# Making the keys and values of the second cross attention in the combine of the first mixture of experts

### What is the reference?

```python
def cross_attention(h, memn, wq, wkv, wo):
    q = (h @ wq).reshape(B, S, X_HEADS, X_HD)                 # S = 1024, 4 heads of 128
    kv = (memn @ wkv).reshape(B, M, 2, X_HEADS, X_HD)         # M = 256, D = 1024
    s = jnp.einsum('bqhd,bkhd->bhqk', q, kv[:, :, 0]).astype(F32) * (X_HD ** -0.5)
    p = jax.nn.softmax(s, axis=-1)
    o = jnp.einsum('bhqk,bkhd->bqhd', p.astype(kv.dtype), kv[:, :, 1]).reshape(B, S, X_W)
    return o @ wo

def reference(...):
    memn = rmsnorm(mem, g_mem)
    for i in range(DEPTH):                                    # DEPTH = 2
        ...                                                   # i = 0: hyena and differential attention; i = 1: window attention
        h = rmsnorm(x, c_norm[i])
        x = x + cross_attention(h, memn, c_wq[i], c_wkv[i], c_wo[i])
        h = rmsnorm(x, f_norm[i])
        x = x + hier_moe(h, ..., f_w_gate[i], f_w_up[i], f_w_down[i])   # top 2 of 32 experts
    return rmsnorm(x, g_final)
```

### What was edited?

For the second cross attention alone, the projections of keys and values leave the loop over heads. Their weights (2 MB for the keys, 2 MB for the values) are loaded on SyncE's queue at the end of the first expert loop, into buffers of expert weights: the keys' ahead of the window attention's weights, once the last large block's gate product is done; the values' behind them, once the last down product is done. TensorE makes all keys (32 matmuls of 256 columns) ahead of the combine's transposes, and the values (16 matmuls of 512 columns) in threes after each of the first six transposed blocks. ScalarE copies both over the normed memory, which nobody reads any more, ahead of the last two blocks' copies. The combine's banks are laid out anew. In the second cross attention the scores now follow directly on the queries' projection and wait for ScalarE's copy of the queries. The first cross attention is as it was.

```diff
--- before.py
+++ after.py
@@ -108,7 +108,7 @@
 
         self.ahead = {n: [stack.enter_context(nc.semaphore(f"ahead_{n}{k}")) for k in range(c)]
                       for n, c in (("spectra", 1), ("diff", 3), ("hyproj", 2), ("conv", 2), ("eout", 6), ("cross0", 6), ("cout0", 4),
-                                   ("gqa", 6), ("oout", 6), ("cross1", 6), ("cout1", 4), ("moe0", 3), ("moe1", 3))}
+                                   ("gqa", 6), ("oout", 6), ("cross1", 6), ("cout1", 4), ("moe0", 3), ("moe1", 3), ("kv", 2))}
         self.pool_dma = iter([stack.enter_context(nc.semaphore(f"pool_dma{n}")) for n in range(35)])
 
     def a(self, at, n, p0=0, p1=P):
@@ -1710,6 +1710,15 @@
         .then_inc(m.ahead[f"cross{layer}"][3 * (h % 2) + t], 16)
 
 
+KV_W = [MT0 + 4 * S, MT0]
+
+
+def load_memory_weights(m, eng, d, t):
+
+    w = d["c_wkv"][1].rearrange("(c p) n -> p c n", p=P)[:, :, t * XH * P:(t + 1) * XH * P]
+    eng.dma_start(m.a(KV_W[t], KC * XH * P).rearrange("p (c n) -> p c n", c=KC), w).then_inc(m.ahead["kv"][t], 16)
+
+
 def cross_attention(nc, m, d, layer, ahead):
 
     w0 = W0
@@ -1721,6 +1730,15 @@
     sm0 = pt0 + 2 * S
     assert sm0 + 48 <= CO_W[0]
     SCALE = 128 ** -0.5
+    made = layer == 1
+    TS = range(1) if made else range(3)
+
+    def keys(h):
+        return m.a(ME0 + h * M_LEN, M_LEN) if made else m.a(k0 + (h % 2) * M_LEN, M_LEN)
+
+    def values(h, b):
+        return m.a(ME0 + D + b * XH * P + h * P, P) if made else m.a(v0 + (h % 2) * M_LEN + b * P, P)
+
     with Phase(nc, f"cross{layer}") as ph:
         w_in = [[m.ahead[f"cross{layer}"][3 * s + t] for s in range(2)] for t in range(3)]
         qp, kp, vp, kv_ok, q_ok = ph.sem("qp"), ph.sem("kp"), ph.sem("vp"), ph.sem("kv_ok"), ph.sem("q_ok")
@@ -1730,7 +1748,7 @@
             @block.sync
             def _(sp):
                 for h in range(2, XH):
-                    for t in range(3):
+                    for t in TS:
                         sp.wait_ge((qp, kp, vp)[t], h - 1)
                         load_cross_weights(m, sp, d, layer, h, t)
                 ahead(sp)
@@ -1740,10 +1758,13 @@
                 def project(h):
                     s = h % 2
                     w = lambda t, c: w0 + ((3 * s + t) * KC + c) * P
-                    for t in range(3):
+                    for t in TS:
                         pe.wait_ge(w_in[t][s], 16 * (h // 2 + 1))
                         if h >= 1 and t == 0:
-                            pe.wait_ge(kv_ok, 2 * h)
+                            if made:
+                                pe.wait_ge(q_ok, h)
+                            else:
+                                pe.wait_ge(kv_ok, 2 * h)
                         if h >= 2 and t == 0:
                             pe.wait_ge(pt_ok, 2 * (h - 1))
                             pe.wait_ge(mixed, h - 1)
@@ -1771,19 +1792,21 @@
                 def scores(h):
                     s = h % 2
                     pe.wait_ge(q_ok, h + 1)
-                    pe.wait_ge(kv_ok, 2 * h + 1)
+                    if not made:
+                        pe.wait_ge(kv_ok, 2 * h + 1)
                     if h >= 1:
                         pe.wait_ge(exped, h)
                     for u in range(NB):
                         x = nc.tensor.matmul(m.bank(2 + u // 2, M_LEN, at=(u % 2) * M_LEN),
-                                             m.a(q0 + s * S + u * P, P), m.a(k0 + s * M_LEN, M_LEN),
+                                             m.a(q0 + s * S + u * P, P), keys(h),
                                              start=True, stop=True)
                     x.then_inc(scored, 1)
 
                 def outputs(h):
                     s = h % 2
                     pe.wait_ge(p_ok, h + 1)
-                    pe.wait_ge(kv_ok, 2 * min(h + 2, XH))
+                    if not made:
+                        pe.wait_ge(kv_ok, 2 * min(h + 2, XH))
                     pe.wait_ge(q_ok, min(h + 2, XH))
                     if h >= 1:
                         pe.wait_ge(mixed, h)
@@ -1795,7 +1818,7 @@
                     pe.wait_ge(pt_ok, 2 * h + 2)
                     for half in range(2):
                         for b in range(2):
-                            x = nc.tensor.matmul(m.bank(half), m.a(v0 + s * M_LEN + b * P, P),
+                            x = nc.tensor.matmul(m.bank(half), values(h, b),
                                                  m.a(pt0 + b * S + half * BANK, BANK),
                                                  start=(b == 0), stop=(b == 1))
                     x.then_inc(pv, 1)
@@ -1814,6 +1837,8 @@
                     s = h % 2
                     act.wait_ge(qp, h + 1)
                     nc.scalar.activation(m.a(q0 + s * S, S), m.bank(0, S), ACT.Copy).then_inc(q_ok, 1)
+                    if made:
+                        return
                     act.wait_ge(kp, h + 1)
                     nc.scalar.activation(m.a(k0 + s * M_LEN, M_LEN), m.bank(6, M_LEN),
                                          ACT.Copy).then_inc(kv_ok, 1)
@@ -2213,7 +2238,11 @@
             sp.wait_ge(downed, 2 * i + 2)
             load(2, 1, small)
         if ahead is not None:
+            sp.wait_ge(gated, trips * 2 + 1)
+            load_memory_weights(m, sp, d, 0)
             ahead(sp)
+            sp.wait_ge(downed, trips * 2 + 2)
+            load_memory_weights(m, sp, d, 1)
 
     @block.gpsimd
     def _(pool):
@@ -2462,7 +2491,8 @@
     y_in = [ph.pool_dma(m) for s in range(NS)]
     added, squared, g_in, var_ok = ph.sem("added"), ph.sem("squared"), ph.sem("g_in"), ph.sem("var_ok")
     rooted, inverted, normed = ph.sem("rooted"), ph.sem("inverted"), ph.sem("normed")
-    turned, copied, stored = ph.sem("turned"), ph.sem("copied"), ph.sem("stored")
+    turned, copied, stored, kv_ok = ph.sem("turned"), ph.sem("copied"), ph.sem("stored"), ph.sem("kv_ok")
+    TURN_BANK, K_BANK, V_BANK = (0, 4), 2, 6
 
     @block.gpsimd
     def _(pool):
@@ -2516,8 +2546,14 @@
             act.wait_ge(turned, b + 1)
             to = m.A[:, HT0 + b * P:HT0 + b * P + (KC - 1) * S + P]
             to = bass.AP(tensor=to.tensor, offset=to.offset, ap=[to.ap[0], [S, KC], [1, P]])
-            nc.scalar.activation(to, m.bank(2 * (b % 2), D).rearrange("p (c t) -> p c t", c=KC),
+            nc.scalar.activation(to, m.bank(TURN_BANK[b % 2], D).rearrange("p (c t) -> p c t", c=KC),
                                  ACT.Copy).then_inc(copied, 1)
+
+        def copy_memory():
+
+            act.wait_ge(kv_ok, 1)
+            for at, bank in ((0, K_BANK), (D, V_BANK)):
+                nc.scalar.activation(m.a(ME0 + at, D), m.bank(bank, D), ACT.Copy)
 
         for b in range(NB):
             act.wait_ge(added, 2 * b + 2)
@@ -2530,20 +2566,43 @@
             if out is None and b >= 2:
                 copy(b - 2)
         if out is None:
+            copy_memory()
             copy(NB - 2)
             copy(NB - 1)
 
     if out is None:
         @block.tensor
         def _(pe):
+            def memory_keys():
+
+                pe.wait_ge(m.ahead["kv"][0], 16)
+                for h in range(XH):
+                    for c in range(KC):
+                        nc.tensor.matmul(m.bank(K_BANK + h // 2, M_LEN, at=(h % 2) * M_LEN),
+                                         m.a(KV_W[0] + (c * XH + h) * P, P), m.a(ME0 + c * M_LEN, M_LEN),
+                                         start=(c == 0), stop=(c == KC - 1))
+
+            def memory_values(first, last):
+
+                pe.wait_ge(m.ahead["kv"][1], 16)
+                for n in range(first, last):
+                    b, c = n // KC, n % KC
+                    x = nc.tensor.matmul(m.bank(V_BANK + b), m.a(ME0 + c * M_LEN + b * P, P),
+                                         m.a(KV_W[1] + c * XH * P, XH * P), start=(c == 0), stop=(c == KC - 1))
+                if last == 2 * KC:
+                    x.then_inc(kv_ok, 1)
+
+            memory_keys()
             for b in range(NB):
                 pe.wait_ge(normed, b + 1)
                 if b >= 2:
                     pe.wait_ge(copied, b - 1)
                 for c in range(KC):
-                    x = nc.tensor.transpose(m.bank(2 * (b % 2), P, at=c * P),
+                    x = nc.tensor.transpose(m.bank(TURN_BANK[b % 2], P, at=c * P),
                                             m.a(h0 + (b % 2) * D + c * P, P), m.ident())
                 x.then_inc(turned, 1)
+                if b < 6:
+                    memory_values(3 * b, min(3 * b + 3, 2 * KC))
 
     @block.sync
     def _(sp):
@@ -2593,7 +2652,7 @@
     def cross_ahead(layer):
         def load(eng):
             for h in range(2):
-                for t in range(3):
+                for t in range(3 if layer == 0 else 1):
                     load_cross_weights(m, eng, d, layer, h, t)
         return load
```

### What did one profiled run look like?

One profiled execution on the slowest core, in us unless ns is written; L12 is line 12 of the kernel. 1 busy time (PEld: TensorE's weight loads), 2 busy tenths in 40 slices (PEclk: granted clock), 3 DMA queues, 4 the chain that ended last, 5 costly groups with the idle time before them and its releaser, 6 DMA issues. The chain is left out here.

```text
span 3263.1 us, 29975 instructions
## 1 busy us (share of the span) xinstructions
PE 2927.6 (90%) x10794; PEld 1530.4 (47%) x10794; DVE 862.2 (26%) x1743; ACT 708.8 (22%) x1346; POOL 198.3 (6%) x253
## 2 busy tenths in 40 slices
PE   6989998989999896999999689998998869999993
PEld 4844554546545543444444345445455434444441
DVE  4433344655511123000000216244121230000004
ACT  2124444010002221111111214233122201111112
POOL 0030000000000002000000200000000020000002
PEclk8999999999999997999999889999999979999997
DMA  5181020111311034899999910012020259999996
GB/s 158 78 346 43 13 71 14 51 52 39 131 30 50 15 131 154 349 410 405 406 410 402 321 45 14 1 39 59 0 65 18 122 182 390 403 401 411 402 409 265
DMA packets 166407, 596.01 MB, mean 183 GB/s; under 512 B 41480, under 2 KB 103816, under 8 KB 139306
## 3 DMA queue, kind: packets, MB, share of 16 engines
q1 hardware_dynamic: 132218, 484.02, 39.3%
q0 software_dynamic: 22656, 75.55, 6.1%
q10 hardware_dynamic: 11440, 35.20, 2.8%
HBM read 523.36 MB, written 71.37 MB: 182 GB/s over the span
## 5 line engine op out<-in xcount | busy, mean ns | idle before, releaser
L2261 PE MATMUL psum<-sbuf 128*128 128x512 f32 x1024 | 453.4, 601 | 3.4 <-ACT sbuf L2377 2.2
L222 PE MATMUL psum<-sbuf 128*128 128x512 f32 x768 | 334.4, 597 | 11.3 <-PEq L153 11.3
L2261 PEld LDWEIGHTS psum<-sbuf 128*128 128x128 f32 x1024 | 194.1, 192 | 239.2 <-issue 234.3
L222 PEld LDWEIGHTS psum<-sbuf 128*128 128x128 f32 x768 | 146.6, 192 | 195.2 <-issue 195.2
L2303 PE MATMUL psum<-sbuf 128*128 128x512 f32 x512 | 230.0, 603 | 1.4 <-ACT sbuf L2391 1.4
L2273 PE MATMUL psum<-sbuf 128*64 128x512 f32 x512 | 226.6, 595 | 2.2 <-ACT sbuf L2377 2.2
L2275 PE MATMUL psum<-sbuf 128*64 128x512 f32 x512 | 226.6, 596 | 0.0
L2449 DVE TENSOR_TENSOR sbuf<-sbuf,psum 128x512 f32<-128x512 f32 x32 | 22.0, 688 | 620.0 <-PE psum L2261 618.4
L1479 PE MATMUL psum<-sbuf 128*128 128x512 f32 x384 | 170.7, 606 | 9.0 <-issue 9.0
L843 PE MATMUL psum<-sbuf 128*128 128x512 f32 x384 | 170.7, 605 | 6.9 <-DVE sbuf L1063 3.7
L1180 PE MATMUL psum<-sbuf 128*128 128x512 f32 x384 | 169.2, 600 | 6.0 <-PEq L153 6.0
(11 more groups left out here) (323 smaller groups left out, 3537.8 us busy)
## 6 DMA issues: line engine op xcount, KB each, us to landing
sbuf<-in_f_w_gate SPq DMA_DIRECT2D x64, 2048.0 KB, 13.5
sbuf<-in_f_w_up SPq DMA_DIRECT2D x64, 2048.0 KB, 18.1
sbuf<-in_f_w_down SPq DMA_DIRECT2D x64, 2048.0 KB, 18.1
y_slots<-sbuf POOLq DMA_DIRECT2D x48, 512.0 KB, 19.9
y_slots<-sbuf ACTq DMA_DIRECT2D x32, 512.0 KB, 11.6
sbuf<-in_e_w_in SPq DMA_DIRECT2D x24, 512.0 KB, 3.9
sbuf<-in_x SPq DMA_DIRECT2D x2, 4096.0 KB, 15.5
spectra<-sbuf ACTq DMA_DIRECT2D x8, 1024.0 KB, 3.9
```

The costliest lines, as they stand in the source:

```text
L222: t = nc.tensor.matmul(m.bank(2 * (blk % 4) + h), m.a(MT0 + c * S + blk * P, P), m.a(ww[c] + h * BANK, BANK), start=(c == 0), stop=(c == n ...
L2261: x = nc.tensor.matmul(m.bank(b), m.a(xt0 + c * P, P), m.a(wat[0][t] + c * EH, EH), start=(c == 0), stop=(c == KC - 1))
```

### How fast was the old version?

| what | before |
|---|---|
| time, median of 3 runs | 3264.79 us |
| profiled execution, time and span | 3264.69 us, 3263.1 us |
| TensorE busy | 2927.6 us (90%) |
| VectorE, ScalarE, GpSimd busy | 862.2, 708.8, 198.3 us |
| granted TensorE clock, mean of the span | 0.95 |
| DMA over the span | 596.01 MB, mean 183 GB/s |
| expert down weights (2048 KB) from issue to landing, median | 18.1 us |
| store of a small expert block (L2406; ScalarE's queue, all stores to y_slots), median | 11.6 us |

### What was expected?

TensorE bounds the second cross attention; stores' landing, gathers, then VectorE bound the first combine. 22.5 us saved less 6 given back leaves 16.5 us net, about 3248.5 us; the range runs from nearly no collision to 14 us of it.

### What happened to the run time?

Run time went down by 0.58%.

| what | before | after |
|---|---|---|
| time, median of 4 runs | 3264.36 us | 3243.41 us (3242.16 to 3248.59) |
| ratio to before | | 0.9942, 95% interval 0.9929 to 0.9954 |
| profiled execution, time and span | 3264.69, 3263.1 us | 3244.41, 3242.8 us |
| TensorE busy | 2927.6 us | 2922.5 us |
| DMA over the span | 596.01 MB | 595.99 MB |

The kernel became 20.95 us faster by the medians; the ratio gives 19 us, and its interval 15 to 23 us. TensorE's busy time fell by only 5.1 us and the bytes are all but the same: the work was moved, not saved.

What follows compares the result with a forecast made beforehand.

Steps and rivals of the forecast that it cites:

- The saving per head: Second cross attention: 7.02 us of keys' and values' products leave TensorE's path per head, 28.1 us over four heads.
- newly exposed waiting for ScalarE's copy of the queries: Second cross attention: the scores now wait for a copy the products hid, 1.4 us a head, 5.6 us.
- The combine's price: First combine: 6 us given back, 4.5 us for DMA and 1.5 us for the tail.
- DMA traffic that delays VectorE's first addition: First combine: extra weights delay the last stores and first gathers, on which that addition waits; 4.5 us.
- Which load costs: Before the first gather: part of 4 MB more fits at DMA share 0.46, the rest delays last stores and first gathers.
- The keys fit: Before the combine: keys, some 14 us at full clock, fit between last expert product (about 1843) and first transpose (near 1860).
- The values at half clock: Combine blocks: three matmuls take about 2.6 us against 2.01 us idle; TensorE falls 0.6 us behind per block, 3.5 in six.
- the whole tail: End of the first combine: TensorE's lag, partly won back in the last two blocks, and ScalarE's extra copies; 1.5 us.
- ScalarE's copies of keys and values: End of the first combine: two extra copies come where TensorE still turns; counted within the 1.5 us tail.
- The strongest way to no gain: First combine: stores land some 15 us later, gathers lose 5 us, values 4 us; 24 us given back, 3266 us.

### Why was the prediction right, and where it was short?

The main cause: the kernel went from 3264.36 to 3243.41 us because the projections of keys and values left a stage that TensorE bounds (busy for 124.98 of its 141.69 us) and went into one in which it mostly waited, the combine at the end of the first mixture of experts. The second cross attention shrank from 141.69 to 117.11 us. With that stage's change alone, and none of the loads, products and copies in the combine, it took 117.10 us. Of the 24.6 us gained, 5.8 us are given back in the combine, through DMA traffic. That leaves 18.8 us; the medians show 20.95 us, the ratio of 0.9942 gives 19 us.

- **The saving per head was right.** The forecast was 7.02 us of products off TensorE's path per head, less 1.4 us of newly exposed waiting for ScalarE's copy of the queries. A head in the steady state went from 32.26 us (2437.68 to 2469.94) to 26.61 us (2432.23 to 2458.84), 5.65 us less, so 1.37 us are given back per head; the timeline shows 1.11 us of it as idle. Four heads make 22.6 us against 22.5 us forecast.
- **Two microseconds of clock were not foreseen.** Ahead of the last head's outputs TensorE is idle for 7.3 us, in which the granted clock falls to 0.50, and then turns the probabilities. In the kernel before they ran at 0.50 for most of their 5.70 us; after the change the clock was back at 1.00 and they took 3.70 us. This repeated: 3.70 us in all four profiled kernels with the shorter stage, 5.70 and 5.63 us in both with the old one. What in the shorter stage moves the clock's return was not isolated.
- **The combine's price was right in sum: 6 us forecast, 5.8 us measured; its split was not.** The forecast put 4.5 us on DMA traffic that delays VectorE's first addition and 1.5 us on TensorE's and ScalarE's added work at the end. Measured, the first addition was 5.26 us later and the rest of the combine 0.55 us longer. The kernel before with the two loads added, and nothing else, was 5.96 us slower (ratio 1.0018, interval 1.0008 to 1.0027), and the phase behind the combine, the window attention, began 55.86 us after the last expert copy, against 56.13 after the full change and 50.32 before. With all added products and copies but no loads it began after 50.25 us. So the price is the loads, and the added work costs at most 0.5 us (50.25 against 49.78 us with none of it, each from one execution).
- **Which load costs.** The forecast let part of the 4 MB fit where the DMA share had been 0.46, ahead of the gathers, and the rest delay them; that happened, though not by the keys' bytes lying in the lull. The keys' 2 MB had landed by 1836.7 us, before the lull (from about 1846 us). They pushed the window attention's weights into it: the last of these was issued by 1848.50 instead of 1839.02 us. With the keys' load as the only one the DMA share of the lull was 0.95, the first gather was issued 5.80 instead of 4.32 us after the last expert copy, and the window attention began 1.3 us later than with no loads. The values' 2 MB were issued 2.9 us before the first gather, landed 14.0 us later, and so met the gathers; added to the keys' they cost 4.6 us more. From the issue of the first gather to the first addition it took 1851.82 - 1847.64 = 4.18 us before, 4.93 us with the keys' load alone, and 1859.34 - 1851.48 = 7.86 us with both, where the values' load runs on another queue at the same time. The Trainium skill, "DMA: Bandwidth & Descriptors", section "Queues, rings and completion order", says that each DMA engine takes turns between its queues packet by packet. The longer gathers agree with that in kind; no run here shows the turns themselves.
- **The keys fit, as forecast** (about 14 us between the last expert product and the first transpose): they took 14.08 us and finished 8.94 us early. Most of that slack comes from the delay of the first addition; in the kernel with the added work but no loads they finished 3.19 us early.
- **The values at half clock: the term was mis-sized, and luck kept it small.** The forecast took 2.6 us for three values' products at a clock of 0.50, against 2.01 us of TensorE's idle time per block, so that it would fall behind by 0.6 us per block, 3.5 us in six. But 2.6 us is their length at a clock of 1.00, where a block's three were measured at 2.74 us with their pipelined end. At 0.50 the first three held TensorE for 4.64 us (1870.15 to 1874.79). Had the clock stayed low, as the forecast took it, TensorE would have fallen behind by some 2.6 us in each of the five blocks that get three products (the sixth gets one), about 13 us (an estimate: five times 4.64 - 2.01), with only the last blocks to win some of it back. The forecast put 1.5 us on the whole tail. The second wrong step cancelled the first: the clock did not stay low. Behind the first three products it was 1.00, a block's transposes and products took 1874.79 to 1878.24, 3.45 us, less than VectorE's 3.98 us per block, and TensorE caught up. It had sat idle half the time before the change, at 0.50 throughout; now it had no pause. The Trainium skill, "TensorE: Matmul & The Clock Gate", section "Part 1: The HAM clock gate", states that the throttled clock is the default, and that activity releases it. The trace agrees: without a pause the clock was 0.50 from 1870.26 to 1874.26 us and 1.00 in the 16 us behind.
- **ScalarE's copies of keys and values (1.93 us) cost nothing.** The forecast had them come while TensorE still turns the last blocks, and so they did: from VectorE's last norm to the end of ScalarE's last copy it took 1889.23 - 1884.86 = 4.37 us before and 1897.08 - 1892.75 = 4.33 us after.

The forecast gain was 16.5 us, to about 3248.5 us, and the measured one 20.95 us. Of the 4.4 us missing, 2.0 are the clock in the last head and 0.2 the combine's price; the rest is not placed by any one step. In the profiled pair the stretches outside the two stages differ by +2.26 us (up to the last expert copy), -2.23 us (window attention up to the second cross attention) and -1.56 us (behind it). In the three profiled kernels without the two loads the last expert copy came at 1843.32, 1843.37 and 1846.82 us, so the first difference is within the scatter between executions. The stretch of the window attention took 485.70 to 486.27 us in these three, and 483.64, 484.77 and 485.13 us in the three with one or both loads (the full change: 483.64); whether the loads shorten it is not shown. About 1.2 us of the -2.23 us is the clock at the window attention's start: before, it read 0.50 for the first 4 us and 0.57 over the next two; after, 0.50 for 2 us and 0.68 over the next two. But it came back as early (0.50, then 0.77) in the kernel with none of the added work in the combine, so this is not shown to be the change's doing.

The strongest way to no gain that the forecast named, last stores landing 15 us later behind 4 MB of weights, did not come: the first gather was issued 1.6 us later.

### What carries over to other kernels?

Look for two stages, one that an engine bounds and an earlier one where it waits for others, and for work of the first whose inputs are ready in the second; total busy time hardly moves (here by 5 us of 2928) and the time does by 21. Price the move by the resource that the earlier stage really waits for: here 28 us of TensorE work were nearly free and 2 MB of weights, issued 2.9 us before the first gather, were not. And count what the moved work had been hiding: 1.4 us per head of waiting for a ScalarE copy came to light. Take a product's length only together with the clock of the row it is read from: 2.6 us at a clock of 1.00 was 4.64 us at 0.50.

### What did the runs show of the hardware that was not expected?

After an idle of 7.3 us TensorE's clock stayed at 0.50 for differing times though the work that followed was the same: it still read 0.50 from 2513.10 to 2517.10 us in the kernel before, 8.8 us after TensorE resumed at 2508.32, while after the change it read 1.00 from 2496.30, 4.7 us after it resumed at 2491.57. In the combine a stretch without gaps (from 1868.40 us, back at 1.00 from 1874.26 us) brought the clock up where half-idle transposes had kept it at 0.50 all along. Whether the gaps or the kind of work matters was not isolated. Transposes alone did it once: in the kernel before with the two loads added, the last two blocks' transposes ran without a pause (3.79 us from 1888.05 us), and the clock read 1.00 from 1893.40 to 1895.40 us. In the kernel before, after the same two blocks (3.79 us from 1884.38 us), it stayed at 0.50.
